# Prompts' attention: reciprocals taken from the accumulators, one weight fold placed later in the step

### What is the reference?

```python
# layer 0: two softmaxes per head, 4 heads, value width 128
s = jnp.einsum('bqhmd,bkhmd->bhmqk', qb, k).astype(jnp.float32) * scale
p = jax.nn.softmax(s, axis=-1)
w = p[:, :, 0] - lam * p[:, :, 1]
o = jnp.einsum('bhqk,bkhd->bqhd', w.astype(v.dtype), v)
o = rms_norm(o, subln_g) * (1.0 - lam_init)
y_b = o.reshape(b, length, DF_HEADS * DF_DV) * jax.nn.silu(df_g)
out = jnp.concatenate([y_a, y_b], axis=-1) @ w_out
...
# layer 1: one softmax per head, 8 query heads, 2 kv heads
p = jax.nn.softmax(s, axis=-1)
o = jnp.einsum('bgrqk,bkgd->bqgrd', p.astype(v.dtype), v).reshape(b, length, D_MODEL)
out = (o * jax.nn.silu(g)) @ w_out
...
x = x + gate * out
```

### Which lines change?

In `F 0` the sums were copied from the accumulators to `small` by two copies, and the reciprocals were taken from the copies. They are now taken from the accumulators. In layer 0 the one reciprocal of twelve values becomes one of six ahead of the product `o1` and one of two behind it, and the one operation that makes the four factors of `o1` becomes two. In layer 1 there is one reciprocal of six and one of two. In `walk_units`, `D` moves from behind `F u 0` to the end of the unit, behind `F t 4`.

```diff
--- before.py
+++ after.py
@@ -577,8 +577,6 @@
                         if back and t >= 0:
                             yield "F", t, 1
                         yield "F", u, 0
-                        if back and u < 2:
-                            yield "D", u, 0
                         if back:
                             yield "F", u, 3
                         if w >= 0:
@@ -588,6 +586,8 @@
                             yield "F", t, 4
                             if more:
                                 yield "X", t, 0
+                        if back and u < 2:
+                            yield "D", u, 0
                     yield "R", last - 1 - back, 0
                     yield "N", last - 1 - back, 0
                     if more:
@@ -2447,19 +2447,16 @@
                             if i >= 2:
                                 dve.wait_ge("att_dve", (tag, "on", i - 2))
                             low = pball[:, 2048:3072].rearrange("p (b c) -> p b c", b=2)
-                            ve.tensor_copy(sm[:, 0:6].rearrange("p (b c) -> p b c", b=2), low[:, :, 128:390:130]
-                                           ).then_inc(*done("att_dve"))
-                            ve.tensor_copy(sm[:, 8:12:3] if l == 0 else sm[:, 6:8], pb[6][:, 128:260:130]).then_inc(
-                                *done("att_dve", (tag, "sum", i)))
-                            dve.wait_ge("att_dve", (tag, "sum", i))
+                            r = sm[:, 12:18] if l == 0 else sm[:, 9:15]
+                            ve.reciprocal(r.rearrange("p (b c) -> p b c", b=2), low[:, :, 128:390:130]).then_inc(
+                                *done("att_dve", (tag, "r", i) if l == 0 else None))
                             if l == 0:
-                                ve.reciprocal(sm[:, 12:24], sm[:, 0:12]).then_inc(*done("att_dve", (tag, "r", i)))
                                 dve.wait_ge("att_dve", (tag, "r", i))
-                                ve.scalar_tensor_tensor(
-                                    sm[:, 24:28].rearrange("p (b c) -> p b c", b=2),
-                                    sm[:, 12:18].rearrange("p (b c) -> p b c", b=2)[:, :, 0:2], neglam[:],
-                                    sm[:, 0:12].rearrange("p (c b x) -> p b c x", c=2, b=2)[:, :, :, 2],
-                                    ALU.mult, ALU.mult).then_inc(*done("att_dve", (tag, "c", i)))
+                                rb = sm[:, 12:18].rearrange("p (b c) -> p b c", b=2)[:, :, 0:2]
+                                cb = sm[:, 24:28].rearrange("p (b c) -> p b c", b=2)
+                                for c, total in ((0, low[:, :, 388]), (1, pb[6][:, 128:260:130])):
+                                    ve.scalar_tensor_tensor(cb[:, :, c], rb[:, :, c], neglam[:], total, ALU.mult, ALU.mult
+                                                            ).then_inc(*done("att_dve", (tag, "c", i)))
                                 dve.wait_ge("att_dve", (tag, "c", i))
                                 o1 = o1f.rearrange("p (b c) d -> p b c d", b=2)
                                 o = osb[i % 2].rearrange("p (b c) d -> p b c d", b=2)
@@ -2467,12 +2464,13 @@
                                                  sm[:, 24:28].rearrange("p (b c) -> p b c", b=2).unsqueeze(3).to_broadcast(
                                                      [128, 2, 2, 128]), ALU.mult).then_inc(*done("att_dve", (tag, "o1", i)))
                                 dve.wait_ge("att_dve", (tag, "o1", i))
+                                ve.reciprocal(sm[:, 20:24:3], pb[6][:, 128:260:130]).then_inc(*done("att_dve"))
                                 for c, ps in ((0, low[:, :, 260:388]),
                                               (1, pb[6][:, 0:260].rearrange("p (b d) -> p b d", b=2)[:, :, 0:128])):
                                     ve.tensor_tensor(o[:, :, c, :], ps, o1[:, :, c, :], ALU.add).then_inc(
                                         *done("att_dve", (tag, "take", i)))
                             else:
-                                ve.reciprocal(sm[:, 9:17], sm[:, 0:8]).then_inc(*done("att_dve", (tag, "r", i)))
+                                ve.reciprocal(sm[:, 15:17], pb[6][:, 128:260:130]).then_inc(*done("att_dve", (tag, "r", i)))
                                 if i >= 2:
                                     dve.wait_ge("att_pe", (tag, "T", i - 2))
                                 dve.wait_ge("att_dve", (tag, "r", i))
```

### Where does the old version spend its time?

One profiled execution on the slowest core, in us unless ns is written; L12 is line 12 of the kernel. 1 busy time (PEld: TensorE's weight loads), 2 busy tenths in 40 slices (PEclk: granted clock), 3 DMA queues, 4 the chain that ended last, 5 costly groups with the idle time before them and its releaser, 6 DMA issues.

```text
span 838.8 us, 14582 instructions; the slowest of 8 cores (814.3 to 838.8 us)
## 1 busy us (share of the span) xinstructions
PE 700.7 (84%) x4848; PEld 399.8 (48%) x4848; DVE 486.5 (58%) x920; ACT 438.9 (52%) x922; POOL 138.4 (17%) x108
## 2 busy tenths in 40 slices
PE   1269999997786988999988859889898989898883
PEld 0134444465634654444567336635644554553451
DVE  1564766783327985758753258843543663570575
ACT  2703579431355856554522368569545538844542
POOL 3000020120022421201210044202005411010000
PEclk9999999998997999999999979999998999999998
DMA  8991993689725007665889260039734006594012
GB/s 175 244 147 36 192 161 40 78 103 167 151 58 77 3 1 97 76 79 76 100 130 151 74 101 2 1 54 165 147 67 51 1 2 79 88 187 152 26 77 103
DMA packets 102363, 77.98 MB, mean 93 GB/s; under 512 B 3753, under 2 KB 97611, under 8 KB 102284
## 3 DMA queue, kind: packets, MB, share of 16 engines
q0 software_dynamic: 82240, 45.88, 43.3%
q1 hardware_dynamic: 20044, 31.10, 11.0%
HBM read 101.87 MB, written 20.97 MB: 146 GB/s over the span
## 4 chain that ended last, share of the span: by engine, by line
PE 51%; DVE 20%; ACT 11%; DMA 9%; issue 8%; DVEq 0%; ACTq 0%; POOLq 0%; POOL 0%; SPq 0%
PE pball L992 13%; PE pball L858 11%; PE pball L1211 10%; PE pball L1081 4%; DVE sb_region L2181 4%; DMA ndk<-sb_ring 4%; DVE sb_x L2544 3%; DMA ndv<-sb_ring 2%; ACT sb_region L1768 2%; DVE sb_region L2184 2%; ACT sb_region L1771 2%; DMA sb_x<-w_mod 2%; PE pball L1113 2%; PE pball L699 2%; PE pball L1167 1%
## 5 line engine op out<-in xcount | busy, mean ns | idle before, releaser
L1840 ACT ACTIVATE sb_region<-pball 128x1024 bf16<-128x1024 f32 x64 | 63.6, 1019 | 42.0 <-PE pball L1113 41.9
L992 PE MATMUL pball<-sb_hT,sb_wbuf 128*128 128x512 bf16 x320 | 74.0, 385 | 1.4 <-DVE sb_gate_bc L2525 1.4
L992 PE MATMUL pball<-sb_region,sb_wbuf 128*128 128x512 bf16 x320 | 74.1, 385 | 0.0
L1831 ACT COPY sb_ring<-pball 128x256 f32<-128x256 f32 x80 | 29.2, 372 | 76.6 <-DMA ndv<-sb_ring 21.9
L1211 PE MATMUL pball<-sb_wide,sb_ybuf 128*128 128x256 bf16 (+1 forms) x256 | 48.1, 332 | 10.9 <-DVE sb_x L2544 9.7
L992 PEld LDWEIGHTS pball<-sb_hT,sb_wbuf 128*128 128x128 bf16 x320 | 30.9, 99 | 38.7 <-issue 4.6
L992 PEld LDWEIGHTS pball<-sb_region,sb_wbuf 128*128 128x128 bf16 x320 | 31.0, 99 | 36.8 <-issue 2.7
L2095 DVE SCALAR_TENSOR_TENSOR sb_region<-sb_region,sb_vA 128x1024 f32<-128x1024 f32 x24 | 30.8, 1285 | 30.3 <-ACT sb_region L1700 30.3
L2450 DVE COPY sb_small<-pball 128x6 f32<-128x6 f32 x32 | 5.0, 157 | 74.5 <-PE pball L1167 74.5
L1167 PE MATMUL pball<-sb_region 128*128 128x130 bf16 x512 | 39.6, 236 | 9.9 <-DVE sb_ring L2472 9.7
L1646 ACT ACTIVATE sb_ring<-sb_x 128x1024 bf16<-128x1024 f32 (+1 forms) x32 | 33.1, 1035 | 27.9 <-DVE sb_x L2544 27.9
(11 more groups left out here) (208 smaller groups left out, 1523.3 us busy)
## 6 DMA issues: line engine op xcount, KB each, us to landing
sb_wbuf<-ev_w_in POOLq DMA_DIRECT2D x20, 512.0 KB, 8.5
sb_x<-xp SPq DMA_DIRECT2D x16, 512.0 KB, 8.4
y_p<-sb_x SPq DMA_DIRECT2D x16, 512.0 KB, 3.1
sb_wbuf<-od_w_in POOLq DMA_DIRECT2D x14, 512.0 KB, 7.3
sb_ring<-ev_w_in POOLq DMA_DIRECT2D x12, 512.0 KB, 8.8
sb_x<-w_mod POOLq DMA_DIRECT2D x4, 1024.0 KB, 34.5
sb_modw<-w_mod POOLq DMA_DIRECT2D x8, 512.0 KB, 6.3
sb_ring<-w_mod POOLq DMA_DIRECT2D x8, 512.0 KB, 7.4
```

The costliest lines, as they stand in the source:

```text
L992: mm = te.matmul(pb[b], wb[:, kc, c2 * 128:(c2 + 1) * 128], HT(*a.tag)[:, kc, tb * 512:(tb + 1) * 512], start=(kc == 0), stop=(kc == 7))
L1840: ac.activation(E[i % 8], pball[:, b * 512:(b + 2) * 512], AF.Exp, scale=a.scale).then_inc(*done("att_act", (a.tag, "E", i)))
```

### How fast was the old version?

| | |
|---|---|
| median of 3 runs | 841.66 us (839.25 to 843.66) |
| profiled execution, its own time | 840.24 us |
| its span (core 1, the slowest) | 838.8 us |
| odd cores 1, 3, 5, 7 (prompts) | 838.8, 836.8, 830.4, 835.8 us |
| even cores 0, 2, 4, 6 (latents) | 817.0, 821.0, 821.8, 814.3 us |
| busy on core 1: PE, DVE, ACT, POOL | 700.7, 486.5, 438.9, 138.4 us |
| chain that ended last, by engine | PE 51%, DVE 20%, ACT 11%, DMA 9%, issue 8% |

### Faster or slower?

The kernel needs nearly the same time, 0.33% less.

| | before | after |
|---|---|---|
| median of 20 runs | 841.41 us | 839.02 us |
| ratio, 95% interval | | 0.9967 (0.9952 to 0.9981) |
| profiled execution: its own time, span | 840.24, 838.8 us | 839.68, 838.0 us |
| odd cores 1, 3, 5, 7 | 838.8, 836.8, 830.4, 835.8 us | 826.2, 830.1, 838.0, 831.4 us |
| VectorE busy, instructions, slowest core | 486.5 us, 920 | 482.6 us, 904 |

The kernel is 0.33% faster, about 2.8 us (by the interval 1.6 to 4.0 us). The ratio leaves out slow runs, in which one die is granted a lower clock: one of the 20 before, two of the 20 after. The odd cores of one execution differ by up to 12 us among themselves, so the span of one core cannot show where 2.8 us went. The distances inside the `att` stages can: most of them repeat to 0.02 us from core to core where the granted clock is the same.

A forecast was written before the change was run, and what follows sets the result against it. On the odd cores, VectorE's work through F 0, which TensorE's value products await, was taken to bound layer 0. The terms 2.2 + 1.0 + 0.5 = 3.7 us gave 838.0 us; range: a 5.5 us gain to about 845.5 us.

The forecast's parts named there:

- each of sixteen units of layer 0 gains what F 0 loses: Layer 0, VectorE: a shorter F 0 frees the accumulators sooner; net 0.14 us per unit, 2.2 us over 16 units.
- The fold: VectorE: its second half, 2.28 us, moves behind the gate multiplication that frees bank 7; 0.5 us per group, 1.0 us.
- Layer 1: VectorE idles there for TensorE, so faster reciprocals only shorten the first unit: 0.25 us for each group, 0.5 us.
- The other side: Layer 0: three small operations reading accumulators cost 0.15 us more each; F 0 grows 0.3 us per unit; about 845.5 us.

### Why was the prediction nearly right in its total and wrong in one of its terms?

**The outcome.** The change made the kernel 0.33% faster (0.9967, 0.9952 to 0.9981), about 2.8 us, where 3.7 us were forecast. The interval, 1.6 to 4.0 us, holds both. The main cause is the second interval of each layer 0 attention stage, from the start of the second `F 0` to that of the third: it fell from 8.59 to 7.81 us. With the fold moved alone it was 8.01 us, with the reciprocals alone 8.40 us. Over two stages this is 1.56 us. Layer 1 gives 0.5 us, and all later units of layer 0 together 0.3 us.

**The term that missed: each of sixteen units of layer 0 gains what F 0 loses, 2.2 us in all.** The loss was sized well: it was estimated at 0.14 us, and `F 0`, from its first instruction to the additions, went from 1.78 to 1.62 us. But the reciprocals alone gave 0.35 us in a stage of layer 0, 0.7 us over both where 2.2 us were forecast. The forecast allowed the gain up to 0.25 us per unit, TensorE's idle time ahead of the value products. It took that idle time for the whole distance to the next bound. There was a second loop of nearly the same length: the residual add frees the bank for the output projection, behind the projection TensorE transposes, VectorE multiplies with the gate, and then adds again. `F 0` isn't part of it. It takes 6.43 us, `F 0`'s loop took 6.54 us. So a unit that waits for this loop wins 0.11 us. Until VectorE's wait for the transposition has grown to 0.47 us, a unit wins 0.18 us: in half of the stages the fourth interval was 6.36 us, but in only two of eight the fifth still was. The sixth interval got longer in six of eight, from 6.11 to about 6.35 us. From the fourth `F 0` to the stage's end 40.09 us became 39.87 us. With `F 0` cut by another 0.22 us, this was still 39.86 us and VectorE idled 0.2 us longer for the transposition, though the units ahead of it gained another 0.57 us in a stage; with 0.43 us of the projection's matmuls left out as well, the unit fell from 6.44 to 6.18 us. The reciprocals alone measured 1.0000 (0.9976 to 1.0025), and the traces give them 1.3 us, 0.58 us of it in layer 1.

The trace before already showed that TensorE's idle time is no measure of the gain. On core 1, group P, the wait ahead of the value products was 0.25, 0.37 and 0.47 us in three units running. It grows by about 0.11 us a unit, which fits the difference between the two loops. On cores 3 and 7 it stood at 0.46 to 0.47 us from the fourth unit on, and there too a unit took 6.54 us.

**Part of the gain was lost where the lower clock reaches further into the units; this is argued from the order of events, not shown by a run.** In each layer 0 stage TensorE is granted 1.2 GHz for some stretches around the first units, after it was largely idle (before, core 1, the 4 us from 493: 0.38 us busy). The last of them ends 13.5 to 16.2 us behind the first `F 0` before, 11.4 to 15.1 us after. The change brings the third `F 0` 0.8 us nearer to the second, and so nearer to this rise: on average the rise came 0.8 us ahead of the third `F 0` before and 0.5 us ahead after. In the 16 stages before and after, where the clock rose 1.0 us or more ahead of the third `F 0`, the next interval was 6.54 to 6.55 us before and 6.36 to 6.37 us after; where it rose 0.7 us ahead, 6.56 and 6.60 us; where it rose 0.3 us ahead to 0.4 us behind, 6.88 to 7.13 us; and where it rose 1.6 us behind, 7.73 us. Before, 2 of 8 stages had such an interval of over 6.6 us, after 5 of 8. That the clock makes the interval longer rests on this order and on the matmuls' own times (eight of the output projection, wholly at 1.2 GHz, take 1.92 us from 500.84 us on core 1 before; at 2.4 GHz they take 1.03 us); no run changed the clock alone. The granted clock of these traces is at every moment either 0.5 or 1.0. By this the trace agrees with the Trainium skill, "TensorE: Matmul & The Clock Gate", Part 1, which names these two states of the clock and says that the lower is what the engine has after idle time.

**The fold: 0.5 us for each group.** Right, and a little small: the move alone took 0.58 us from the second interval in seven of eight stages. The 0.54 us for which TensorE had waited for the gate multiplication were the right thing to read, and with the fold behind it TensorE went on without this wait while the fold still ran.

**Layer 1: only the first unit gains, 0.25 us for each group.** Right: 0.25 and 0.26 us, and in the later units the saving became idle time of VectorE (2.18 to 2.48 us), waiting for the transposition.

**The other side: small operations cost more on the accumulators.** They don't in these traces. The reciprocal of six values from the accumulators lasts 0.186 us. From SBUF it was 0.205 us for eight values and 0.228 us for twelve, 6 ns a value, which makes an estimated 0.193 us at six. A factor operation of two values that reads the accumulators lasts 0.213 us, the one of four values on SBUF lasted 0.225 us. The Trainium skill, "Perfetto Trace Analysis", section "Optimizing Scalar/DVE Operations", puts VectorE's overhead per instruction at about 60 ns on SBUF and 125 ns on PSUM, and the latency in a profile at about twice that; by it the six-value reciprocal would be profiled some 130 ns longer, an estimate from these figures. The lengths in this trace don't show it. `F 0` as a whole lost what the removed copies had cost less the added operations.

### What carries over to other kernels?

The idle time that an engine has in front of a step is at best the upper limit of what a faster step can win; the real one is set by the next loop, which may avoid that step altogether. Follow each bank or buffer of the unit once around, write down the length of each loop, and take the difference of the two longest as the gain per settled unit. Where a large operation on a filled engine stands ahead of a small one that frees a shared buffer, changing their order can be worth more than making every small one cheaper: here, by the traces, moving one fold won 0.58 us in a stage of layer 0, and the shorter `F 0` of its units 0.35 us.

### What did the runs show of the hardware?

Two small VectorE operations back to back that read the accumulators take little more than one: reciprocals of six and two values started 0.10 us apart, and two factor operations together lasted 0.34 us, against 0.23 us for the one of four values before. An operation that waits for the one ahead of it comes much later: from the end of one small operation to the start of one that needs its result, 0.10 to 0.11 us passed each time, so that 0.29 us lay between the two starts (reciprocal at 279.93 for 0.18 us, next start 280.22).

The moment at which TensorE's clock rises differs between cores that do the same work: in group Q of the kernel before, it came 13.5 to 16.2 us behind the first `F 0`, with all first intervals at 5.99 us. The interval that followed the third `F 0` went from 6.54 to 7.73 us with it, over three times what the reciprocals won in a stage.
